# Attention with both heads of a pair in one step per token tile

## The diff under test

A pair now has three steps instead of six units. One step is one token tile for both heads. TensorE's score products alternate between head 0 (rows 0 to 63, bank 0) and head 1 (rows 64 to 127, bank 1), and its value products between output columns 0 to 63 and 64 to 127 of bank 4. VectorE's copy, bias addition, maximum and reciprocal, and ScalarE's copy of the transposed probabilities, cover both heads in one instruction; the exponential and the scaling remain one instruction per head. The two score banks, the two halves of the probabilities and of their transposes now belong to the two heads, so a step has no second buffer. The order on each engine changes too: the scores of the next tile are issued right after the transposes, two pieces of projection lie between transposes and values, and VectorE does one late sum while the exponentials run and three after the scaling. The core of the diff follows; the lines taken out stand in the kernel before, and the names of the steps for the semaphores are left out.

```diff
+                def scores(t, j):
+
+                    if t:
+                        pe.wait_ge(dve_done, dve_at(f"s{t - 1}.{j}"))
                     elif j:
+                        pe.wait_ge(dve_done, dve_at(f"s{LAST_T}.{j - 1}"))
+                    if t == 0:
                         pe.wait_ge(act_done, act_at(f"k.{j}"))
+                    if t == 1:
                         pe.wait_ge(dve_done, dve_at(f"ck.{j}"))
+                    for n in range(1 if t == 0 else 2):
+                        for h in range(2):
+                            rows = slice(64 * h, 64 * h + 64)
+                            q, k = qT[rows, j % 2, t * P:(t + 1) * P], kT[rows, j % 2, :]
+                            if t == 0:
+                                mm = nc.tensor.matmul(R.B[h][:, 0:SEQ], q, k[:, 0:SEQ], start=True, stop=True)
+                            elif n == 0:
+                                mm = nc.tensor.matmul(R.B[h][:, 0:DEC], q, k[:, SEQ:TOK], start=True, stop=True)
+                            else:
+                                mm = nc.tensor.matmul(R.B[h][:, DEC:TOK], q, ckT[rows, j % 2, :], start=True, stop=True)
+                    mm.then_inc(pe_done, pe_inc(f"s{t}.{j}"))
+
+                def weighed(t, j):
+                    pe.wait_ge(dve_done, dve_at(f"p{t}.{j}"))
+                    if t:
+                        pe.wait_ge(act_done, act_at(f"pt{t - 1}.{j}"))
+                    elif j:
+                        pe.wait_ge(act_done, act_at(f"pt{LAST_T}.{j - 1}"))
+                    for h in range(2):
+                        for b in range(1 if t == 0 else 3):
+                            mm = nc.tensor.transpose(R.B[2 + h][:, b * P:(b + 1) * P], Pn[:, h, b * P:(b + 1) * P], R.ident[:, :])
+                    mm.then_inc(pe_done, pe_inc(f"pt{t}.{j}"))
+
+                def valued(t, j):
+
+                    pe.wait_ge(act_done, act_at(f"pt{t}.{j}"))
                     if t == 0:
                         pe.wait_ge(dve_done, dve_at(f"v.{j}"))
                         if j:
                             pe.wait_ge(act_done, act_at(f"out.{j - 1}"))
+                    if t == 1:
                         pe.wait_ge(R.ctx_v_in[j % 2], 16 * (j // 2) + 16)
+                    values = [V[:, j % 2, 0]] if t == 0 else [V[:, j % 2, 1], V[:, j % 2, 2], cv[:, j % 2]]
                     for b, x in enumerate(values):
+                        for h in range(2):
+                            cols = slice(64 * h, 64 * h + 64)
+                            mm = nc.tensor.matmul(R.B[4][cols, t * P:(t + 1) * P], x[:, cols], PT[:, h, b * P:(b + 1) * P],
+                                                  start=(b == 0), stop=(b == len(values) - 1))
+                    mm.then_inc(pe_done, pe_inc(f"pv{t}.{j}"))
+
+                def fill(i, j):
+                    if j < LAST:
+                        project(i, j + 1)
+                    else:
+                        modulate(i)
 
                 turned_keys(0)
                 scores(0, 0)
                 for j in pairs:
+                    for t in range(TT):
+                        fill(4 * t, j)
+                        weighed(t, j)
+                        if t < LAST_T:
+                            scores(t + 1, j)
+                        elif j < LAST:
+                            scores(0, j + 1)
+                        fill(4 * t + 1, j)
+                        if t == LAST_T and j < LAST:
                             turned_keys(j + 1)
+                        fill(4 * t + 2, j)
+                        valued(t, j)
+                        fill(4 * t + 3, j)
...
+                    for t in range(TT):
                         n = SEQ if t == 0 else TOK
+                        act.wait_ge(dve_done, dve_at(f"max{t}.{j}"))
+                        if t:
+                            act.wait_ge(pe_done, pe_at(f"pt{t - 1}.{j}"))
                         elif j:
+                            act.wait_ge(pe_done, pe_at(f"pt{LAST_T}.{j - 1}"))
+                        for h in range(2):
+                            u = 2 * t + h
+                            i = nc.scalar.activation(Pn[:, h, 0:n], S[:, h, 0:n], ACT.Exp, bias=neg[:, u:u + 1], accum_out=tot[:, u:u + 1])
+                        i.then_inc(act_done, act_inc(f"exp{t}.{j}"))
+                        if t == 0 and j:
                             out(j - 1)
+                        if t and j == LAST:
+                            gate_rows(2 * t - 2, 2 * t)
+                        elif t == 1:
+                            queries(j + 1)
+                        elif t == 2:
+                            keys(j + 1)
+                        act.wait_ge(pe_done, pe_at(f"pt{t}.{j}"))
+                        if t:
+                            act.wait_ge(pe_done, pe_at(f"pv{t - 1}.{j}"))
                         elif j:
+                            act.wait_ge(pe_done, pe_at(f"pv{LAST_T}.{j - 1}"))
+                        nc.scalar.activation(PT[:, :, 0:n], R.PS[:, 2:4, 0:n], ACT.Copy).then_inc(act_done, act_inc(f"pt{t}.{j}"))
+                gate_rows(4, 8)
                 out(LAST)
...
+                def scored(t, j):
                     n = SEQ if t == 0 else TOK
+                    dve.wait_ge(pe_done, pe_at(f"s{t}.{j}"))
+                    if t:
+                        dve.wait_ge(act_done, act_at(f"exp{t - 1}.{j}"))
                     elif j:
+                        dve.wait_ge(act_done, act_at(f"exp{LAST_T}.{j - 1}"))
                     if t == 0:
+                        a = nc.vector.tensor_copy(S[:, :, 0:n], R.PS[:, 0:2, 0:n])
                     else:
+                        if t == 1:
                             dve.wait_ge(windowed, j + 1)
+                        nc.vector.tensor_tensor(S[:, :, 0:DEC], R.PS[:, 0:2, 0:DEC], bias[:, j % 2, :, t - 1, :], ALU.add)
+                        a = nc.vector.tensor_copy(S[:, :, DEC:TOK], R.PS[:, 0:2, DEC:TOK])
+                    a.then_inc(dve_done, dve_inc(f"s{t}.{j}"))
+                    dve.wait_ge(dve_done, dve_at(f"s{t}.{j}"))
+                    nc.vector.tensor_reduce(neg[:, 2 * t:2 * t + 2], S[:, :, 0:n], AX.X, ALU.max, negate=True).then_inc(dve_done, dve_inc(f"max{t}.{j}"))
+
+                def weighed(t, j):
+                    n = SEQ if t == 0 else TOK
+                    dve.wait_ge(act_done, act_at(f"exp{t}.{j}"))
+                    nc.vector.reciprocal(inv[:, 2 * t:2 * t + 2], tot[:, 2 * t:2 * t + 2]).then_inc(dve_done, dve_inc(f"inv{t}.{j}"))
+                    dve.wait_ge(dve_done, dve_at(f"inv{t}.{j}"))
+                    for h in range(2):
+                        u = 2 * t + h
+                        a = nc.vector.tensor_scalar(Pn[:, h, 0:n], Pn[:, h, 0:n], inv[:, u:u + 1], None, ALU.mult)
+                    a.then_inc(dve_done, dve_inc(f"p{t}.{j}"))
 
                 turned_keys(0)
                 for j in pairs:
+                    for t in range(TT):
+                        scored(t, j)
                         next_sum()
+                        if t == 0:
                             dve.wait_ge(projected, proj_at("v", j))
                             if j >= 2:
                                 dve.wait_ge(stored, 32 * (j - 1))
                             nc.vector.tensor_copy(V[:, j % 2, :, :], R.B[7][:, 0:TOK].rearrange("p (t n) -> p t n", t=TT)).then_inc(dve_done, dve_inc(f"v.{j}"))
+                        weighed(t, j)
+                        for _ in range(3):
+                            next_sum()
+                    if j < LAST:
+                        turned_keys(j + 1)
```

More of the change, by code:

```diff
@@ L559, in attention @@
         neg, tot, inv = sb("neg_max", [P, 6]), sb("total", [P, 6]), sb("inv_total", [P, 6])
-        units = [(h, t) for h in range(2) for t in range(TT)]
+        LAST_T = TT - 1
         zeros, zeros_set = sb("zero_rows", [P, 256]), R.early_sem("zero_rows_set")
@@ L568, in pe_turn @@
         def pe_turn(j):
[L569 to L575, removed]
+            for t in range(TT):
+                yield f"pt{t}.{j}"
+                if t < LAST_T:
+                    yield f"s{t + 1}.{j}"
                 elif j < LAST:
-                    yield f"s{u - 4}.{j + 1}"
+                    yield from (f"s0.{j + 1}", f"ck.{j + 1}", f"kp.{j + 1}")
+                yield f"pv{t}.{j}"
         pe_done = R.early_sem("attn_pe_done")
-        pe_inc, pe_at = steps(["ck.0", "kp.0", "s0.0", "s1.0"] + [x for j in pairs for x in pe_turn(j)])
+        pe_inc, pe_at = steps(["ck.0", "kp.0", "s0.0"] + [x for j in pairs for x in pe_turn(j)])
         def act_turn(j):
-            for u in range(6):
-                yield f"exp{u}.{j}"
-                if u == 0 and j:
+            for t in range(TT):
+                yield f"exp{t}.{j}"
+                if t == 0 and j:
                     yield f"out.{j - 1}"
-                yield f"pt{u}.{j}"
-                if u in (2, 4) and j < LAST:
-                    yield f"{'q' if u == 2 else 'k'}.{j + 1}"
```

(81 more changed lines are left out.)

44 lines of the change are left out of this document (removed).

## The program it belongs to

```python
def context_attention(q, k, v):            # the 128 prompt tokens
    ...
    s = jnp.einsum("bqhd,bkhd->bhqk", qi, k).astype(jnp.float32) * scale
    p = jax.nn.softmax(s, axis=-1).astype(v.dtype)
    return jnp.einsum("bhqk,bkhd->bqhd", p, v)

def neighbourhood_attention(q, k, v, ck, cv, rel_bias):   # the 256 sample tokens
    ...
    s_loc = jnp.einsum("bqhd,brkhd->bhqrk", qi, kb).astype(jnp.float32) * scale
    s_loc = s_loc + bias[None].astype(jnp.float32)
    s_loc = jnp.where(col_ok[:, None, :], s_loc, NEG_INF).reshape(b, h, GRID_W, wr * GRID_W)
    s_ctx = jnp.einsum("bqhd,bkhd->bhqk", qi, ck).astype(jnp.float32) * scale
    p = jax.nn.softmax(jnp.concatenate([s_loc, s_ctx], axis=-1), axis=-1).astype(v.dtype)
    ...
    return (jnp.einsum("bhqrk,brkhd->bqhd", p_loc, vb)
            + jnp.einsum("bhqk,bkhd->bqhd", p_ctx, cv.astype(v.dtype)))
```

## The kernel as it stood

| | before |
|---|---|
| time, median of 3 runs (lowest to highest) | 1692.44 us (1691.04 to 1696.71) |
| span of the profiled execution | 1688.1 us |
| mean granted TensorE clock in it | 0.932 of full speed |
| TensorE (PE) busy | 1509.6 us, 89% |
| VectorE (DVE) busy | 1168.0 us, 69% |
| ScalarE (ACT) busy | 746.3 us, 44% |
| six pairs of the attention | about 100 to 279 us from the start |

### Its profile

One profiled execution on the slowest core, in us unless ns is written; L12 is line 12 of the kernel. 1 busy time (PEld: TensorE's weight loads), 2 busy tenths in 40 slices (PEclk: granted clock), 3 DMA queues, 4 the chain that ended last, 5 costly groups with the idle time before them and its releaser, 6 DMA issues. The chain is left out here.

```text
span 1688.1 us, 33755 instructions
## 1 busy us (share of the span) xinstructions
PE 1509.6 (89%) x13439; PEld 1234.6 (73%) x13439; DVE 1168.0 (69%) x1567; ACT 746.3 (44%) x1148; POOL 266.1 (16%) x278
## 2 busy tenths in 40 slices
PE   4789999799999997989999998978898999999981
PEld 1456666699999996576776777857777888888871
DVE  1159883689877736576777777564588788889874
ACT  3112223542323234352452442243477777778863
POOL 3321110332222220110101101001101111011111
PEclk8799998899999989999999997886999999999996
DMA  8795651188766502201101010041998999999984
GB/s 325 218 325 187 201 190 50 66 262 248 245 205 215 167 31 77 82 7 43 33 23 43 8 43 4 4 171 56 360 361 315 348 365 367 392 390 368 364 307 156
DMA packets 157424, 321.55 MB, mean 190 GB/s; under 512 B 13155, under 2 KB 104629, under 8 KB 151157
## 3 DMA queue, kind: packets, MB, share of 16 engines
q1 hardware_dynamic: 129590, 200.79, 33.1%
q0 software_dynamic: 26416, 114.28, 19.6%
q10 hardware_dynamic: 1296, 4.72, 0.7%
HBM read 298.63 MB, written 24.25 MB: 191 GB/s over the span
## 5 line engine op out<-in xcount | busy, mean ns | idle before, releaser
L3177 DVE TENSOR_TENSOR gate_up_low<-expert_gate_up,gate_up_high 128x1408 fp32r<-128x1408 f32 x107 | 168.7, 1621 | 27.2 <-ACT gate_up_high L3101 26.9
L3001 PE MATMUL banks<-gate_up_high,gathered_split 128*128 128x512 f32 (+1 forms) x432 | 167.7, 388 | 11.7 <-DVE gate_up_low L3177 6.7
L3003 PE MATMUL banks<-gate_up_high,gathered_split 128*128 128x512 f32 (+1 forms) x432 | 164.2, 380 | 0.0
L3002 PE MATMUL banks<-gate_up_low,gathered_split 128*128 128x512 f32 (+1 forms) x432 | 163.5, 379 | 0.0
L3101 ACT ACTIVATE gate_up_high<-expert_gate_up 128x1408 fp32r<-128x1408 f32 x107 | 144.0, 1375 | 33.7 <-PE banks L3003 25.8
L3173 DVE TENSOR_TENSOR down_low<-front,down_high 128x1024 fp32r<-128x1024 f32 x99 | 118.8, 1220 | 52.4 <-ACT down_high L3094 52.1
L3094 ACT ACTIVATE down_high<-front 128x1024 fp32r<-128x1024 f32 x99 | 102.7, 1053 | 76.8 <-PE banks L3003 61.4
L1358 DVE SCALAR_TENSOR_TENSOR mod_sums<-next_mod_w,silu_cond,mod_sums 128x2048 f32<-128x2048 f32 x48 | 125.5, 2661 | 2.0 <-DMA mod_sums<-in_mod_b 2.0
L1207 PE MATMUL banks<-ffn_in_high,gate_up_w_high 128*128 128x384 f32 x352 | 119.2, 338 | 4.6 <-DVE ffn_in_low L1339 4.6
L1209 PE MATMUL banks<-ffn_in_high,gate_up_w_low 128*128 128x384 f32 x352 | 118.8, 337 | 0.0
L1208 PE MATMUL banks<-ffn_in_low,gate_up_w_high 128*128 128x384 f32 x352 | 118.7, 337 | 0.0
(11 more groups left out here) (455 smaller groups left out, 3489.3 us busy)
## 6 DMA issues: line engine op xcount, KB each, us to landing
front<-in_moe_w_down POOLq DMA_DIRECT2D x99, 512.0 KB, 5.7
expert_gate_up<-in_moe_w_up SPq DMA_DIRECT2D x57, 704.0 KB, 8.5
expert_gate_up<-in_moe_w_gate SPq DMA_DIRECT2D x57, 704.0 KB, 8.9
next_mod_w<-in_mod_w POOLq DMA_DIRECT2D x24, 1024.0 KB, 5.2
late_w<-in_mod_w POOLq DMA_DIRECT2D x16, 1024.0 KB, 5.2
mixed_by_channel<-in_moe_w_up SPq DMA_DIRECT2D x19, 704.0 KB, 9.4
mixed_by_channel<-in_moe_w_gate SPq DMA_DIRECT2D x19, 704.0 KB, 8.4
front<-in_ffn_w_gate SPq DMA_DIRECT2D x22, 512.0 KB, 6.1
```

What stands on the lines that cost most here:

```text
L3001: nc.tensor.matmul(out, a[0], b[0], start=first, stop=False)
L3002: nc.tensor.matmul(out, a[0], b[1], start=False, stop=False)
L3003: return nc.tensor.matmul(out, a[1], b[0], start=False, stop=last)
L3177: v.tensor_tensor(WL[:, u % SPLIT, :], raw[u % RAW], WH[:, u % SPLIT, :], ALU.subtract).then_inc(low, 1)
```

## Timing with the edit

The edit saved 1.5% of the run time.

| | before | after |
|---|---|---|
| time, median of 4 runs (lowest to highest) | 1693.13 us (1691.04 to 1696.71) | 1666.89 us (1666.33 to 1667.90) |
| ratio, 95% interval | | 0.9845 (0.9831 to 0.9859) |
| span of the profiled execution | 1688.1 us | 1664.6 us |
| a middle pair (third of six) | 29.2 us | 24.6 us |

The account below looks back on a forecast made before the run. VectorE, at about 25.3 us a middle pair, was to become the bound, the pair falling from 29.2 to about 25.5 us. Four such pairs 15 us, the first 2.5, the last 3: 20.5 us in all, to 1672 us (1664 to 1684).

Parts of the forecast that it names:

- The four pairs between the first and the last: Attention's middle pairs: each goes from 29.2 to about 25.5 us, 15 us for the four.
- That the halves overlap: TensorE's attention scores and values: products alternating between two halves of the array overlap, 2.5 to 3 us saved a pair.
- What TensorE saves: Middle attention pair: 2.5 to 3 us by overlap, about 1 us by fewer switches; TensorE needs about 23 us.
- That VectorE becomes the bound: Middle attention pair: VectorE needs about 25.3 us against TensorE's about 23 us and so becomes the bound.
- What VectorE saves by joint instructions: VectorE in the attention: eleven instructions fewer, about 0.15 us of each fixed, give about 1.7 us a pair.
- What the exponentials cost: Attention, tiles 1 and 2: the two exponentials outlast the one late sum beside them, an estimated 0.5 us each.
- The forecast's sum: VectorE's load of a middle pair: 25.8 us, less 1.7, plus 0.5 in each of two tiles, given as about 25.3.
- The last pair: Last attention pair, without late sums and with TensorE busy 28.3 of 28.9 us: about 3 us saved.
- That the later stages only start earlier: Stages behind the attention: not bound by DMA, so they simply start earlier.
- The case for slower: Attention without second buffers: chain waits of 1 us in each of 18 steps, no overlap gained, 1710 us; slower: chance 0.04.

## Looking back

### Why the prediction was right

The forecast was 1672 us (1664 to 1684), 20.5 us less than before; 1666.9 us was measured, 26.2 us less. The main cause is the one forecast: the products of the two heads use different halves of TensorE's array and run at the same time. Scores and values of a middle pair took 8.1 us of TensorE before and 4.1 us after, and its load fell by the same 4.0 us, from 27.2 to 23.2. With a piece of projection put between the heads, so that they cannot overlap, the load was 27.9 us and the kernel took 1687.8 us instead of 1666.9. About 5 of the 26.2 us are not the attention's: they come from a stage that the change does not touch. That the attention alone comes so near the forecast is in part luck. The four pairs between the first and the last gained 17.9 us where 15 was forecast, the first 1.5 where 2.5 was, the last 0.9 where 3 was, and 1.6 us went back behind the last pair, where the copy of its output now waits behind ScalarE's gate rows: 18.7 us in all.

- **That the halves overlap.** It was inferred from 64x64 products of another layer, which started 0.03 us apart; right. Four score records start within 0.54 us where two did. The Trainium skill, "TensorEngine Tiling (Array Packing)", section "Tiling Modes", says that different tiles can load weights and multiply in parallel; the trace agrees, by the 0.54 us.
- **What TensorE saves.** Its load of a middle pair was put at 23 us and came out at 23.2, but the parts were mis-sized and made up for each other. Of about 6 us of scores and values, 2.5 to 3 were to overlap, and half as many switches between groups were to give 1 us. The groups took 8.1 us, the overlap gave all of the 4.0, and nothing is left for the switches.
- **That VectorE becomes the bound.** Right: 24.05 of 24.62 us busy, and with its instructions per head restored the pair grew by as much as its busy time, 0.55 us. TensorE is close behind: without GpSimd's addition VectorE's load fell by 1.85 us and the pair by only 0.9.
- **What VectorE saves by joint instructions.** Mis-sized: 1.7 us a pair was forecast from the fixed part of a lone copy, 0.15 us; about 0.7 us was measured, 0.06 us an instruction. Instructions that follow each other with no semaphore between overlap in part: two copies of 128 columns, 0.28 us each, take 0.48 us together. VectorE's load fell by 1.8 us all the same, which is luck: another 0.65 us is a shorter meeting with GpSimd (one late sum takes 3.22 us where one took 3.87), and some 0.45 us is left by subtraction, perhaps from half as many dependent steps, which was not tried alone.
- **What the exponentials cost.** Beside one late sum, 0.5 us in each of tiles 1 and 2 was forecast; the waits there are 0.18 us each. With no late sum beside them the pair is 1.7 us longer. The forecast's sum has a slip besides: 25.8 - 1.7 + 1.0 is 25.1 and not 25.3 us. These two are most of why a pair of 25.5 us was forecast and 24.6 came.
- **The last pair.** 3 us was forecast, 0.9 came. Its one-column products lie in two clusters, and behind them the granted clock sinks: the mean of the pair is 0.76, where it was 0.82 before, and two gate-row records take 2.05 us where they take 1.1 at the full 2.4 GHz. With these pieces spread out the clock was 0.93 and the pair 23.7 us: what the overlap saved there was lost to the slower clock.
- **That the later stages only start earlier.** This step failed. The stage of the experts became 5.4 us shorter (422.0 to 416.6 us). The change took 52 instructions from ScalarE's attention code by the traces, and so moved all its later code; before, ScalarE stood 3.99 us at the first store of expert rows, and a packet of an instruction queue landed in that time. The kernel before with 18 tiny activations added took 1688.4 us without that stop; the changed kernel with 52 took 1670.4 us with a stop of 5.00 us. That the place of the code decides is thus shown; that the stop is a fetch of instructions is argued from the packet. Against the kernel before without the stop, the change is worth 1688.4 - 1666.9 = 21.5 us by the medians, and about 19.6 us by the two ratios to the kernel before ((0.9961 - 0.9845) x 1693 us). With the stop in both kernels, timed side by side, it is 1694.3 - 1670.4 = 23.9 us. The 20.5 of the forecast lies among these.
- **The case for slower** (single buffers, no overlap) would have needed both. Without the overlap the kernel took 1687.8 us, as long as the kernel before without the stop. The other parts of the change gain 1.3 us in a middle pair (27.9 instead of 29.2 us); the last pair took 34.3 instead of 29.1 us at a clock of 0.70, and so the program gained nothing by them.

### What to carry to other kernels

Where two heads of 64 channels sit in the two halves of the array, put their products next to each other with no other work between; look for records that start in the time of half as many. When two engines fill each other's waits, price both after the change, and keep work beside every chain that lost its second buffer. When a stage that an edit does not touch moves by some us, line the traces up, find the one place where they part, and shift the code by a few tiny instructions before crediting the edit.

### What the runs showed of the hardware

- The order of the two heads' products in the program hardly matters: with all of head 0 ahead of head 1, four score records still started within 0.53 us, value records of head 1 started ahead of some of head 0's, and TensorE's load of a pair rose by only 0.54 us. A piece of projection between the heads kept them apart, and the load rose by 4.7 us.
- An engine can stop in the middle of a kernel at a place that depends on its code: ScalarE stood 3.99 and 5.00 us at an issue that otherwise takes 0.34 to 0.40 us, each time with a packet of an instruction queue inside, which suggests a fetch of instructions. Eighteen tiny activations ahead of it took the stop away.
- GpSimd's addition holds VectorE's late sum: the addition ran from 150.06 to 152.43 us, the sum from 150.30 to 153.52, so it ended 1.09 us after the addition, while alone it takes 1.27 us; without the addition VectorE's load fell by 1.85 us a pair. The Trainium skill, "SBUF — State Buffer", section "SBUF: two separate sides", says that the port pair shared by VectorE and GpSimd goes for a whole instruction to whichever starts first, a VectorE instruction with two inputs in SBUF included, and that the other fully blocks; this trace agrees, by these times.
- After TensorE's wait of 2.06 us in pair 4, four score records took 1.23 us instead of 0.70, the lower of its two clock levels; with that wait gone the pair took 24.6 instead of 27.7 us. Such a wait does not always bring the clock down: with the heads' products one after the other the wait there was 2.36 us, and the four records behind it took 0.71.
